# The last up unit of MLP quarter 0 with seven products instead of eight

## The chip, the cores and the metric

The kernel runs on one core of a Trainium2 chip. The metric is the device time of one execution in microseconds (us), the median of a few executions. TensorE is called PE here, VectorE DVE, ScalarE ACT, GpSimd POOL and the DMA-issuing SyncE SP; PSUM is the memory that PE writes its sums to, in banks of 128 partitions x 512 float32.

## The reference, cut to what matters

Two layers of a decoder trunk with 512 tokens of width 1024. Each has a token mixer and then the MLP, which is the part at hand:

```
h2 = modulate(rmsnorm(x))                 # 512 tokens x 1024
u  = square(relu(h2 @ w_up))              # 1024 -> 4096
x  = x + gate2 * (u @ w_down)             # 4096 -> 1024
```

All in float32.

## The kernel before

**Number format.** PE multiplies in a reduced float32 format, so each operand is split into a high part and the low rest (`h_hi`, `h_lo`, `w_hi`, `w_lo`), and each product is three matmuls: high x high, high x low, low x high. ACT makes high parts (a copy with rounding), POOL the low parts of weights, DVE the low parts of activations.

**Tiling.** Weights come in units of 1024 x 256 (1 MB), one DMA each from SP's queue into one of two slots of `w_raw`; a unit's load waits until POOL has finished with the unit two places before. The MLP of a layer is four quarters f = 0..3; each has four up units (j = 0..3, giving the u tiles 0..7 of 128 rows) and four down units (j = 4..7, named DOWN + d). A *plain* unit is 2 halves x 8 tiles x 3 matmuls of 512 columns, 48 in all, into the two banks `proj`.

**Seven products.** A *seven* unit cuts weight and activation into 2 x 2 blocks and makes seven half-size products instead of eight (Strassen's way): 7 x 4 block pairs x 3 matmuls of 256 columns, 84 in all. It needs sums of blocks: of the weights (`third`, the block A21 in place, and two of `sums_24`, on DVE; split by `seven_split` steps 0 to 4 on ACT; lowered by POOL and by `low_sums` on DVE) and of the activations, T1 to T4 (`sum_t`, `split_t`, `low_t` for the up units, which need sums of h; `sum_tu`, `split_tu`, `low_tu` for the down units, which need sums of u). PE makes the products in the order 1, 5, (4 of the unit before), 6, 3, 2, 7; so product 4 of a unit runs inside the next one. The seven results gather in four banks: the two `chain_bank`s (`att` 0 and 1), `FIRST_TILE` (`att` 2) and `FIFTH` (`att` 3).

**Which units.** Before, seven products are made by the up units of quarters 1 to 3 and the down units 1 to 3 of quarters 0 to 2: 21 of a layer's 32 MLP units. In quarter 0 all four up units are plain. While PE works on them, DVE makes the sums of h and T1 to T4 once for the whole layer; ACT squares each u tile as its half unit ends (`up`, lines L1039 relu, L1044 square, L1047 copy for the sums of u, L1048 high part) and splits weights (L585) and T1 to T4 (L963); three of the four `low_t` are put later, into the units DOWN + 2 and DOWN + 3 and the first unit of quarter 1.

**Order and waits.** Each engine runs a list in the program's order; the lists meet only in counting semaphores. The lines that the steps touch: ACT L603, L606, L608, L613, L611 are `seven_split` 0, 1, 2, 4, 3; DVE L2196 `sum_h`, L2208 `sum_t`, L2213 `low_t`, L2222/L2223 `sum_weights_13`, L2230/L2233 `sum_weights_24`, L2239 `low_sums`, L2245 and L2373 low part of a u tile, L2262 `sum_tu`, L2287 `join_22`; PE L1244 `half_unit`, L1567 `half_product`; POOL L508 to L524 `seven_low`.

Of the kernel before, what the change touches and what calls it, by code (L numbers as in the profile page):

```python
# [13 lines left out]
KT = D // P  # L14
# [24 lines left out]
MLP = MIX + 4  # L39
# [50 lines left out]
SEVEN_UNITS = ([8 * f + m for f in range(1, QUARTERS) for m in range(DOWN)]  # L90
# [6 lines left out]
def is_seven(unit):  # L97

    return unit - MLP in SEVEN_RANK

# [40 lines left out]
def hybrid_trunk(nc, x, c, norm_mix_g, w_in, w_ret_out, w_sb_out, w_mix_out, norm_mlp_g,  # L141
# [7 lines left out]
    with ctx:  # L149
# [136 lines left out]
        def first_u(k):  # L286

            return att[:, (4, 0, 2, 0)[k // 2] + k % 2, :]

        def sums_24(j):  # L290

            return (proj[:, :, :] if 1 <= j < DOWN else att[:, 4:6, :]).rearrange("p a (i n) -> p a i n", i=PAIRS)
# [252 lines left out]
        def _(act):  # L545
# [51 lines left out]
            def seven_split(layer, f, j, which):  # L597

                s, slot = j % 2, 2 * (j % 2)
                q = seven(layer, f, j)  # L600
                if which == 0:
                    act.wait_ge(raw_in[s], 16 * (layer * LAYER_PAIRS + 4 * f + (MLP + j) // 2 + 1))
                    ins = act.activation(w_hi[:, slot, :, :], w_raw[:, s, :, 0:P], ACT.Copy)  # L603
                elif which == 1:
                    act.wait_ge(sums_made, 4 * q + 2)
                    ins = act.activation(wx_hi[:, 0, :, :], raw_block(s)[:, A21, :, :], ACT.Copy)  # L606
                elif which == 2:
                    ins = act.activation(w_hi[:, slot + 1, 0:KT:2, :], third, ACT.Copy)  # L608
                elif which == 3:
                    act.wait_ge(sums_made, 4 * q + 4)  # L610
                    ins = act.activation(wx_hi[:, 1:3, :, :], sums_24(j), ACT.Copy)  # L611
# [137 lines left out]
            for layer in range(DEPTH):  # L749
# [234 lines left out]
                def seven_unit(pair, f, j):  # L984

                    q, up = seven(layer, f, j), j < DOWN
                    after_up, after_seven = 1 <= j < DOWN, j != DOWN + 1
# [8 lines left out]
                    if after_seven:  # L996
                        act.wait_ge(made[7], q)
                    else:
                        products(pair, MLP + DOWN, 1)
# [112 lines left out]
        def _(pe):  # L1112
# [301 lines left out]
            for layer in range(DEPTH):  # L1414
# [198 lines left out]
                def seven_unit(pair, f, j):  # L1613
# [3 lines left out]
                    if j == DOWN + 1 and f == 0:  # L1617
                        pe.wait_ge(tu_made, 4 * (PAIRS * (QUARTERS - 1) * layer + PAIRS))
                    if j >= 2 and j != DOWN + 1 and j != DOWN + 2:
                        tile_read(f, j - 2, 1)  # L1620
                    elif j == 0:
                        tile_read(f - 1, DOWN + 2, 1)
                    elif j == 1:
                        tile_read(f - 1, DOWN + 3, 1)
                    elif f > 0:
                        tile_read(f, j - 3, 1)
# [4 lines left out]
                    if q > 0:  # L1631
                        pe.wait_ge(joined_12, q)
                    half_product(5, wx, in_extra(0), t_block(up, T1), FIFTH, True, False)
                    if j == 0:
                        fourth(pair - 4, f - 1, DOWN + 3)
                    elif j != DOWN + 1:
# [9 lines left out]
                    elif j != DOWN + 1:  # L1646
                        tile_read(f, j - 1, 0)
                    elif f > 0:
# [7 lines left out]
                def quarter(pair, f):  # L1656
                    for m in range(DOWN):
                        if m == f == 0:
                            normed_unit(2 * layer + 1, pair, MLP, at_mlp)
                        elif f == 0:  # L1660
                            whole_unit(pair, MLP + m, h_hi, h_lo)
                        else:
                            seven_unit(pair, f, m)
                    for m in range(4 if f < QUARTERS - 1 else 2 if layer < DEPTH - 1 else 3):
# [3 lines left out]
                        for half in range(2):  # L1668
# [3 lines left out]
                                      (lambda: fourth(pair, f, DOWN - 1)) if begins and f > 0 else None, 2)  # L1672
# [24 lines left out]
        def _(dve):  # L1697
# [281 lines left out]
            for layer in range(DEPTH):  # L1979
# [246 lines left out]
                def sum_weights_24(f, j):  # L2226
# [3 lines left out]
                    dve.tensor_tensor(sums_24(j)[:, 0, :, :], block[:, A21, :, :], block[:, A11, :, :],  # L2230
                                      ALU.subtract).then_inc(sums_made, 1)
                    dve.wait_ge(sums_made, 4 * q + 3)
                    dve.tensor_tensor(sums_24(j)[:, 1, :, :], block[:, A12, :, :], sums_24(j)[:, 0, :, :],  # L2233
                                      ALU.subtract).then_inc(sums_made, 1)

                def low_sums(f, j):

                    dve.wait_ge(seven_hi, 5 * seven(layer, f, j) + 5)
                    dve.tensor_tensor(wx_lo[:, 1:3, :, :], sums_24(j), wx_hi[:, 1:3, :, :],  # L2239
# [32 lines left out]
                def square_first(f, m):  # L2272

                    dve.wait_ge(u_relued, 2 * (4 * ((QUARTERS - 1) * layer + f - 1) + m) + 1)
                    dve.tensor_tensor(u_bank(0), relu_t[:, 0, :], FIRST_TILE, ALU.mult).then_inc(u_ready, 1)

                def square_second(f, m):

                    q = seven(layer, f, m)
                    dve.wait_ge(u_relued, 2 * (4 * ((QUARTERS - 1) * layer + f - 1) + m) + 2)  # L2280
# [35 lines left out]
                def seven_unit(f, j):  # L2316
# [3 lines left out]
                    before_seven, after_up = is_seven(MLP + 8 * nf + nj), 1 <= j < DOWN  # L2320
                    before = (f, j - 1) if j > 0 else (f - 1, 7)
                    after_down = not after_up and j != DOWN + 1
# [4 lines left out]
                    if j != DOWN + 1:  # L2327
# [12 lines left out]
                    if f == 0 and j >= DOWN + 2:  # L2340
                        low_t(j - DOWN - 1)
                    elif f == 1 and j == 0:
                        low_t(T4)
# [10 lines left out]

                def up(f):
                    for m in range(DOWN):
                        if f > 0:
                            seven_unit(f, m)
                            continue
                        for half in range(2):  # L2360
                            k = 2 * m + half
                            if m == 1:
                                sum_h(2 * half)
                                sum_h(2 * half + 1)
                            elif m == 2:
                                sum_t(2 * half)
                                sum_t(2 * half + 1)
                            elif k == KT - 1:
                                sum_weights_13(0, DOWN + 1)
                                low_t(T1)  # L2370
                                sum_weights_24(0, DOWN + 1)
                            dve.wait_ge(u_half, KT * 4 * layer + k + 1)
                            dve.tensor_tensor(y_lo[:, k, :], first_u(k), y_hi[:, k, :], ALU.subtract).then_inc(u_split, 1)  # L2373
                            for i in {5: (0, 1), 6: (2,), 7: (3,)}.get(k, ()):
                                dve.wait_ge(b12_copied, PAIRS * (QUARTERS - 1) * layer + i + 1)
                                for which in range(4):
                                    sum_tu(0, i, which, first_u(2 * i + (which > T1)))

                def down(pair, f):
                    if f > 0:  # L2380
# [81 lines left out]
```

## Time and profile before

| | |
|---|---|
| median of 3 runs | 2265.54 us (2265.51 to 2265.58) |
| the profiled execution | 2265.47 us, of which the profile's span is 2263.7 us |
| PE busy | 2242.4 us, 99% of the span |
| DVE, ACT, POOL busy | 1420.3, 1065.4, 1294.7 us |
| up unit 3 of quarter 0 in layer 0 | 842.00 to 852.88 us of the span |

Times in the timeline are from the start of the span. A row names the start, the duration, the engine and the line, and in brackets idle time just before it with what ended it. Matmuls overlap in the pipeline: each row's duration is longer than the distance to the next one, so stretches of PE work are read from start to start. DVE and ACT rows overlap a little too.

### The profile page before, as it was taken

How to read it: one execution, taken by the hardware profiler on the slowest of the kernel's cores; microseconds unless marked ns; L12 is line 12 of the kernel's file. 1: busy time of each engine (PE TensorE's matmuls, PEld its weight loads, DVE VectorE, ACT ScalarE, POOL GpSimd, SP SyncE). 2: the span in 40 equal slices, each digit the busy share in tenths (PEclk: the TensorE clock that was granted, in tenths of full speed). 3: DMA queues.
4: the chain of work that ended last, by engine and by line, in shares of the span. 5: the costliest groups of instructions: out<-in, count | busy, mean ns of one | idle time of the engine just before them, and what ended most of it. 6: DMA issues, size and time to landing. Idle time of an engine off the chain costs nothing.

```text
span 2263.7 us, 32969 instructions
## 1 busy us (share of the span) xinstructions
PE 2242.4 (99%) x13072; PEld 1940.2 (86%) x13072; DVE 1420.3 (63%) x1967; ACT 1065.4 (47%) x1463; POOL 1294.7 (57%) x1574
## 2 busy tenths in 40 slices
PE   7999999999999999999999999999999999999999
PEld 5888888888888889999988888888888789899998
DVE  5776668546663368878576767441666524798873
ACT  4332233256676265655433323232666843655652
POOL 4554554544454568878555455454444444798783
PEclk9999999999999999999999999999999999999999
DMA  9444544422222322333334544222222222233232
GB/s 303 140 154 155 164 137 149 131 75 75 75 75 80 107 75 94 112 113 94 122 120 152 166 131 154 79 93 93 76 75 70 71 87 91 85 115 99 95 111 75
DMA packets 242106, 252.81 MB, mean 112 GB/s; under 512 B 3984, under 2 KB 237600, under 8 KB 241952
## 3 DMA queue, kind: packets, MB, share of 16 engines
q1 hardware_dynamic: 240272, 247.00, 33.5%
q10 hardware_dynamic: 1680, 3.70, 0.6%
q8 instruction: 104, 1.70, 0.3%
q14 instruction: 50, 0.41, 0.1%
HBM read 248.59 MB, written 2.10 MB: 111 GB/s over the span
## 4 chain that ended last, share of the span: by engine, by line
PE 95%; DVE 2%; ACT 1%; POOL 1%; issue 0%; DMA 0%; SPq 0%; DVEq 0%; ACTq 0%
PE proj L1244 45%; PE att L1567 18%; PE proj L1267 6%; PE proj L1301 4%; PE att L1284 4%; PE proj L1284 4%; PE att L1457 2%; PE att L1507 2%; PE att L1332 2%; PE proj L1332 2%; PE att L1517 1%; PE att L1495 1%; PE att L1439 1%; PE proj L1406 1%; PE att L1470 1%; PE proj L1172 1%
## 5 line engine op out<-in xcount | busy, mean ns | idle before, releaser
L539 POOL TENSOR_TENSOR w_lo<-w_raw,w_hi 128x256 fp32r<-128x256 f32 x1136 | 918.4, 843 | 856.6 <-ACT w_hi L585 719.0
L1244 PE MATMUL proj<-h_hi,w_hi 128*128 128x512 f32 x1024 | 405.5, 396 | 0.0
L1244 PE MATMUL proj<-h_hi,w_lo 128*128 128x512 f32 x1024 | 399.4, 390 | 0.0
L1244 PE MATMUL proj<-h_lo,w_hi 128*128 128x512 f32 x1024 | 398.8, 389 | 0.0
L585 ACT ACTIVATE w_hi<-w_raw 128x1024 fp32r<-128x1024 f32 (+1 forms) x264 | 266.0, 1016 | 229.0 <-PE proj L1244 104.3
L1244 PEld LDWEIGHTS proj<-h_hi,w_lo 128*128 128x128 f32 x1024 | 192.2, 188 | 41.0
L1244 PEld LDWEIGHTS proj<-h_hi,w_hi 128*128 128x128 f32 x1024 | 192.3, 188 | 40.3 <-issue 1.6
L1244 PEld LDWEIGHTS proj<-h_lo,w_hi 128*128 128x128 f32 x1024 | 192.5, 188 | 37.8
L508 POOL TENSOR_TENSOR w_lo<-w_raw,w_hi 128x256 fp32r<-128x256 f32 x168 | 165.4, 1015 | 70.9 <-ACT w_hi L603 70.9
L1244 PE MATMUL proj<-y_hi,w_hi 128*128 128x512 f32 x496 | 193.1, 389 | 0.0
L1244 PE MATMUL proj<-y_lo,w_hi 128*128 128x512 f32 x496 | 193.1, 389 | 0.0
L1244 PE MATMUL proj<-y_hi,w_lo 128*128 128x512 f32 x496 | 192.9, 389 | 0.0
L1739 DVE SCALAR_TENSOR_TENSOR slab<-slab,c_act 128x256 f32<-128x256 f32 x280 | 176.4, 630 | 9.9
L594 ACT ACTIVATE w_hi<-w_raw 128x512 fp32r<-128x512 f32 x64 | 36.9, 625 | 199.5 <-PE proj L1284 130.9
L1244 PEld LDWEIGHTS proj<-y_hi,w_lo 128*128 128x128 f32 x496 | 93.1, 188 | 19.3
L1244 PEld LDWEIGHTS proj<-y_hi,w_hi 128*128 128x128 f32 x496 | 93.1, 188 | 19.1
L1244 PEld LDWEIGHTS proj<-y_lo,w_hi 128*128 128x128 f32 x496 | 93.1, 188 | 18.9
L2103 DVE TENSOR_TENSOR_SCAN slab<-slab,work 128x1280 f32<-128x1280 f32 x32 | 91.4, 2857 | 1.1
L2101 DVE SCALAR_TENSOR_TENSOR work<-att,work 128x1280 f32<-128x1280 f32 x32 | 47.6, 1487 | 60.9 <-ACT work L865 60.9
L2111 DVE TENSOR_TENSOR work<-att,slab 128x1280 f32<-128x1280 f32 x32 | 47.7, 1492 | 51.4 <-PE att L1507 51.4
L828 ACT ACTIVATE work<-proj 128x512 f32<-128x512 f32 x32 | 19.1, 598 | 122.4 <-PE proj L1244 122.4
L513 POOL TENSOR_TENSOR wx_lo<-w_raw,wx_hi 128x256 fp32r<-128x256 f32 x84 | 75.3, 916 | 0.6
(376 smaller groups left out, 5937.3 us busy)
## 6 DMA issues: line engine op xcount, KB each, us to landing
w_raw<-in_w_in SPq DMA_DIRECT2D x88, 1024.0 KB, 5.1
slab<-in_w_ada SPq DMA_DIRECT2D x42, 1024.0 KB, 6.3
w_raw<-in_w_up SPq DMA_DIRECT2D x32, 1024.0 KB, 5.4
w_raw<-in_w_down SPq DMA_DIRECT2D x32, 1024.0 KB, 5.1
w_raw<-in_w_ret_out SPq DMA_DIRECT2D x16, 1024.0 KB, 5.1
w_raw<-in_w_sb_out SPq DMA_DIRECT2D x8, 1024.0 KB, 5.1
w_raw<-in_w_mix_out SPq DMA_DIRECT2D x8, 1024.0 KB, 5.1
ya<-in_x SPq DMA_DIRECT2D x1, 2048.0 KB, 8.1
```

The source lines that it names most:

```text
L508: ins = pool.tensor_tensor(w_lo[:, 2 * s, k:k + 2, :], w_raw[:, s, k:k + 2, 0:P], w_hi[:, 2 * s, k:k + 2, :], ALU.subtract)
L513: ins = pool.tensor_tensor(wx_lo[:, 0, i:i + 2, :], second[:, i:i + 2, :], wx_hi[:, 0, i:i + 2, :], ALU.subtract)
L539: ins = pool.tensor_tensor(w_lo[:, slot, k:k + 2, :], w_raw[:, s, k:k + 2, P * j:P * (j + 1)], w_hi[:, slot, k:k + 2, :], ALU.subtract)
L585: ins = act.activation(w_hi[:, 2 * s + j, ks, :], w_raw[:, s, ks, P * j:P * (j + 1)], ACT.Copy)
L1244: last = pe.matmul(proj[:, j, :], w[:, slot, k, :], a[:, k, :], start=k == 0 and n == 0, stop=k == KT - 1 and n == 2)
L1267: last = pe.matmul(first_bank if j == 0 and first_bank is not None else proj[:, j, :], w[:, slot, k, :], a[:, k, :], start=k == 0 and n == ...
L1284: last = pe.matmul(v_of(t).rearrange("p (a n) -> p a n", a=4), a[:, k, t * P:(t + 1) * P], w[:, :, k, :], start=k == 0 and n == 0, stop=k ...
L1301: last = pe.matmul(proj[:, t // 2, UNIT * (t % 2):UNIT * (t % 2 + 1)].rearrange("p (a n) -> p a n", a=2), a[:, k, t * P:(t + 1) * P], w[:, ...
L1332: last = pe.matmul(dst, w[:, slot, k, :], a[:, k, HALVES[t]], start=k == 0 and i == 0, stop=k == KT - 1 and i == 2)
L1567: last = pe.matmul(bank, w[b][at(i)], rows[a](i), start=begins and i == j == 0, stop=ends and i == PAIRS - 1 and j == 2, skip_group_check= ...
L1739: ins = dve.scalar_tensor_tensor(acc, raw[:, k, :], c_act[:, k:k + 1], acc, ALU.mult, ALU.add)
L2103: own.link(dve.tensor_tensor_scan(logits[:, a, ::-1], carry_t[:, ::-1], terms[:, a, ::-1], 0.0, ALU.mult, ALU.add))
```

## The change

In each layer up unit 3 of quarter 0 becomes a seven unit (22 of 32). Everything that it needs is pulled ahead into the time of up units 0 to 2: on DVE a new list `first_up` with the sums of h, T1 to T4, the weight sums of unit 3, all four `low_t` and the sums of the first six u tiles; on ACT `split_t` and `seven_split` of unit 3 between the u tiles 3 and 5. The u tiles 6 and 7 come out of the seven products as in later quarters, and `down` of quarter 0 takes the order of the later quarters. `sums_24` of this unit lie in `att` 2 and 3, so PE waits for `low_sums` ahead of product 5, which writes `att` 3; in the other seven units that wait stands ahead of product 6. The u tiles 4 and 5 take the banks of tiles 0 and 1.

The diff, cut: left out are the new arguments of `sums_24`, the counters `up_seven` and conditions that only say in general form what was said by number.

```diff
-SEVEN_UNITS = ([8 * f + m for f in range(1, QUARTERS) for m in range(DOWN)]
+SEVEN_UNITS = ([DOWN - 1] + [8 * f + m for f in range(1, QUARTERS) for m in range(DOWN)]
                + [8 * f + DOWN + d for f in range(QUARTERS - 1) for d in (1, 2, 3)])
...
-            return att[:, (4, 0, 2, 0)[k // 2] + k % 2, :]
+            return att[:, (4, 0, 4)[k // 2] + k % 2, :]
...
-            return (proj[:, :, :] if 1 <= j < DOWN else att[:, 4:6, :]).rearrange(...)
+            return (att[:, 2:4, :] if f == 0 and j < DOWN else proj[:, :, :] if 1 <= j < DOWN else att[:, 4:6, :]).rearrange(...)
...
 # ACT: up
-                            if k == 6:
-                                act.wait_ge(tu_made, 4 * (PAIRS * (QUARTERS - 1) * layer + 2))
+                            if k == 4:
+                                act.wait_ge(tu_made, 4 * (PAIRS * (QUARTERS - 1) * layer + 1))
...
-                            if m < 3:
-                                split_weights(pair, MLP + m + 2, half)
-                            if m >= 2:
-                                split_t(2 * (m - 2) + half)
+                            if m == 0:
+                                split_weights(pair, MLP + 2, half)
+                            elif k == 3:
+                                seven_split(layer, 0, 3, 0)
+                                split_t(T1)
+                                split_t(T2)
+                                split_t(T3)
+                                split_t(T4)
+                            elif k == 4:
+                                for which in (1, 2, 4):
+                                    seven_split(layer, 0, 3, which)
+                            elif k == 5:
+                                seven_split(layer, 0, 3, 3)
...
 # ACT: down
-                    if f > 0:
-                        high_u(f, KT - 2)
-                        act.wait_ge(made[7], q)
-                        seven_split(layer, f, DOWN + 1, 0)
-                        relu_second(q - 1)
-                        high_u(f, KT - 1)
-                    else:
-                        seven_split(layer, f, DOWN + 1, 0)
-                        act.wait_ge(t_made, 4 * (layer + 1))
+                    high_u(f, KT - 2)
+                    act.wait_ge(made[7], q)
+                    seven_split(layer, f, DOWN + 1, 0)
+                    relu_second(q - 1)
+                    high_u(f, KT - 1)
...
 # PE: seven_unit
+                    if f == 0 and j == DOWN - 1:
+                        pe.wait_ge(tu_made, 4 * (PAIRS * (QUARTERS - 1) * layer + 2))
...
+                    if f == 0 and j == DOWN - 1:
+                        pe.wait_ge(sums_lo, q + 1)
                     half_product(5, wx, in_extra(0), t_block(up, T1), FIFTH, True, False)
...
 # PE: quarter, the first down unit
-                                      (lambda: fourth(pair, f, DOWN - 1)) if begins and f > 0 else None, 2)
+                                      (lambda: fourth(pair, f, DOWN - 1)) if begins else None, 2)
...
 # DVE: seven_unit
-                    if f == 0 and j >= DOWN + 2:
-                        low_t(j - DOWN - 1)
-                    elif f == 1 and j == 0:
-                        low_t(T4)
...
+                def first_up():
+
+                    dve.wait_ge(h_ready, NORM_STEPS * (2 * layer + 2))
+                    for i in range(PAIRS):
+                        sum_h(i)
+                    first_low_u(0)
+                    sum_t(T1)
+                    first_low_u(1)
+                    sum_t(T2)
+                    sum_t(T3)
+                    first_low_u(2)
+                    sum_t(T4)
+                    first_pairs(0)
+                    sum_weights_13(0, 3)
+                    first_low_u(3)
+                    first_pairs(1)
+                    sum_weights_24(0, 3)
+                    low_t(T1)
+                    low_t(T2)
+                    first_low_u(4)
+                    low_sums(0, 3)
+                    low_t(T3)
+                    first_low_u(5)
+                    first_pairs(2)
+                    low_t(T4)
+                    seven_unit(0, 3)
...
 # DVE: down
-                    if f > 0:
-                        square_first(f, 3)
-                        join_22(seven(layer, f, 3))
-                        sum_weights_13(f, DOWN + 1)
-                        first_of_u(f, 3)
-                        square_second(f, 3)
-                        second_of_u(f, 3)
-                        sum_weights_24(f, DOWN + 1)
+                    square_first(f, 3)
+                    join_22(seven(layer, f, 3))
+                    sum_weights_13(f, DOWN + 1)
+                    first_of_u(f, 3)
+                    square_second(f, 3)
+                    second_of_u(f, 3)
+                    sum_weights_24(f, DOWN + 1)
```

`first_pairs(i)` makes the four u sums of tiles 2i and 2i + 1 (L2262), and `first_low_u(k)` the low part of u tile k (L2373); before, both stood in DVE's loop over the u tiles.

## Rows read from the trace of the kernel before

**Rows 1.** The page: busy us (share of the span) and instructions of each engine
```profile
PE 2242.4 (99%) x13072; PEld 1940.2 (86%) x13072; DVE 1420.3 (63%) x1967; ACT 1065.4 (47%) x1463; POOL 1294.7 (57%) x1574
```

**Rows 2.** Timeline of PE, layer 0, quarter 0: first matmuls of units
```profile
842.00 0.39 PE L1244 MATMUL proj<-h_hi,w_hi 128*128 128x512 f32 x1
...
852.88 0.39 PE L1244 MATMUL proj<-y_hi,w_hi 128*128 128x512 f32 x1
...
863.76 0.28 PE L1567 MATMUL att<-y_hi,w_hi 128*128 128x256 f32 x1
...
872.39 0.28 PE L1567 MATMUL att<-y_hi,w_hi 128*128 128x256 f32 x1
...
875.68 0.36 PE L1567 MATMUL att<-tu_hi,w_hi 128*128 128x256 f32 x1 [0.24 <-DVE att L2287]
...
882.95 0.28 PE L1567 MATMUL att<-y_hi,w_hi 128*128 128x256 f32 x1
...
893.02 0.28 PE L1567 MATMUL att<-h_hi,w_hi 128*128 128x256 f32 x1
```

**Rows 3.** Timeline of PE, layer 0, quarter 1: down units 0 to 2
```profile
933.37 0.40 PE L1244 MATMUL proj<-y_hi,w_hi 128*128 128x512 f32 x1
...
939.75 0.39 PE L1244 MATMUL proj<-y_hi,w_hi 128*128 128x512 f32 x1
...
945.87 0.28 PE L1567 MATMUL att<-y_hi,w_hi 128*128 128x256 f32 x1
...
954.50 0.28 PE L1567 MATMUL att<-y_hi,w_hi 128*128 128x256 f32 x1
...
964.86 0.28 PE L1567 MATMUL att<-y_hi,w_hi 128*128 128x256 f32 x1
```

**Rows 4.** Timeline of ACT, layer 0, quarter 0
```profile
833.08 1.05 ACT L585 ACTIVATE w_hi<-w_raw 128x1024 fp32r<-128x1024 f32 x1
...
842.20 0.60 ACT L1039 ACTIVATE work<-proj 128x512 f32<-128x512 f32 x1 [1.41 <-PE proj L1244]
...
843.46 0.60 ACT L1048 ACTIVATE y_hi<-att 128x512 fp32r<-128x512 f32 x1
843.96 1.05 ACT L585 ACTIVATE w_hi<-w_raw 128x1024 fp32r<-128x1024 f32 x1
...
880.26 1.02 ACT L611 ACTIVATE wx_hi<-att 128x1024 fp32r<-128x1024 f32 x1 [1.01 <-PE att L1567]
```

**Rows 5.** Timeline of DVE, layer 0, quarters 0 and 1
```profile
817.78 0.48 DVE L1884 SCALAR_TENSOR_TENSOR h_lo<-att,n_shift,h_hi 128x256 fp32r<-128x256 f32 x1 [0.16 <-ACT h_hi L689]
...
844.10 0.69 DVE L2373 TENSOR_TENSOR y_lo<-att,y_hi 128x512 fp32r<-128x512 f32 x1 [1.67 <-ACT y_hi L1048]
...
862.43 1.21 DVE L2239 TENSOR_TENSOR wx_lo<-att,wx_hi 128x1024 fp32r<-128x1024 f32 x1
...
875.12 0.41 DVE L2287 TENSOR_TENSOR att<-ada_rows,att 128x256 f32<-128x256 f32 x1
...
938.51 0.69 DVE L2245 TENSOR_TENSOR y_lo<-att,y_hi 128x512 fp32r<-128x512 f32 x1 [0.67 <-ACT y_hi L976]
```

**Rows 6.** Timeline of ACT, layer 1, quarter 0
```profile
1952.56 0.60 ACT L1039 ACTIVATE work<-proj 128x512 f32<-128x512 f32 x1 [1.41 <-PE proj L1244]
```

**Rows 7.** DVE groups by line and shape, 806 to 910 us (busy us, mean ns)
```profile
L2223 DVE TENSOR_TENSOR w_raw<-w_raw 128x512 f32<-128x512 f32 x6 | 6.8, 1133 | 0.0
...
L2196 DVE TENSOR_TENSOR ya<-h_hi,h_lo 128x1024 f32<-128x1024 f32 x4 | 6.4, 1640 | 0.0
...
L2373 DVE TENSOR_TENSOR y_lo<-att,y_hi 128x512 fp32r<-128x512 f32 x8 | 5.5, 690 | 12.1 <-ACT y_hi L1048 12.1
...
L2262 DVE TENSOR_TENSOR work<-att,work 128x256 f32<-128x256 f32 x8 | 3.0, 419 | 0.1
```

**Rows 8.** Windows (busy us per engine, then granted clock, DMA share, GB/s)
```profile
0.00:20.00 20.00, 8.74 (x66) 6.62 (x66) 7.61 (x17) 9.96 (x16) 5.62 (x18) 1.00 0.93 323
```

**Rows 9.** Timeline of PE near the kernel's start
```profile
17.30 1.07 PE L1138 MATMUL att<-slab,work 128*32 128x256 f32 x16 [2.54 <-ACT x_T L572]
```

More of the change, by code:

```diff
@@ L99, in is_seven, with up_seven @@
     return unit - MLP in SEVEN_RANK
+UP_RANK = {unit: rank for rank, unit in enumerate(sorted(u for u in SEVEN_UNITS if u % 8 < DOWN))}
+def up_seven(layer, f, m):
+    return len(UP_RANK) * layer + UP_RANK[8 * f + m]
 def seven(layer, f, j):
@@ L286, in first_u, with sums_24 @@
         def first_u(k):
-            return att[:, (4, 0, 2, 0)[k // 2] + k % 2, :]
-        def sums_24(j):
-            return (proj[:, :, :] if 1 <= j < DOWN else att[:, 4:6, :]).rearrange("p a (i n) -> p a i n", i=PAIRS)
+            return att[:, (4, 0, 4)[k // 2] + k % 2, :]
+        def sums_24(f, j):
+            return (att[:, 2:4, :] if f == 0 and j < DOWN else proj[:, :, :] if 1 <= j < DOWN else att[:, 4:6, :]).rearrange("p a (i n) -> p a i n", i=PAIRS)
         def rstd_of(t):
@@ L610, in seven_split @@
                     act.wait_ge(sums_made, 4 * q + 4)
-                    ins = act.activation(wx_hi[:, 1:3, :, :], sums_24(j), ACT.Copy)
+                    ins = act.activation(wx_hi[:, 1:3, :, :], sums_24(f, j), ACT.Copy)
                 else:
@@ L986, in seven_unit @@
                     q, up = seven(layer, f, j), j < DOWN
-                    after_up, after_seven = 1 <= j < DOWN, j != DOWN + 1
+                    after_seven = is_seven(MLP + 8 * f + j - 1)
+                    after_up = after_seven and 1 <= j < DOWN
                     def ahead(which):
@@ L998, in seven_unit @@
                     else:
-                        products(pair, MLP + DOWN, 1)
+                        products(pair, MLP + j - 1, 1)
                     ahead(0)
@@ L1032, in up @@
                     for m in range(DOWN):
-                        if f > 0:
+                        if is_seven(MLP + 8 * f + m):
                             seven_unit(pair, f, m)
@@ L1601, in wait_t @@
                         pe.wait_ge(tu_ready, 4 * ((QUARTERS - 1) * layer + f) + which + 1)
-                    elif f == 1 and j == 0:
+                    elif f == 0 and j == DOWN - 1:
                         pe.wait_ge(t_ready, 4 * layer + which + 1)
@@ L1616, in seven_unit @@
                     pe.wait_ge(seven_lo, 3 * q + 1)
-                    if j == DOWN + 1 and f == 0:
-                        pe.wait_ge(tu_made, 4 * (PAIRS * (QUARTERS - 1) * layer + PAIRS))
-                    if j >= 2 and j != DOWN + 1 and j != DOWN + 2:
-                        tile_read(f, j - 2, 1)
[L1621 to L1626, printed above, removed]
+                    if f == 0 and j == DOWN - 1:
+                        pe.wait_ge(tu_made, 4 * (PAIRS * (QUARTERS - 1) * layer + 2))
+                    elif j in (0, 1):
+                        tile_read(f - 1, DOWN + 2 + j, 1)
+                    elif j == DOWN + 1 or j == DOWN + 2:
+                        if f > 0 or j == DOWN + 2:
+                            tile_read(f, j - 3, 1)
+                    else:
+                        tile_read(f, j - 2, 1)
                     half_product(1, wide, in_slot(2 * s, 0), block_of(up, 0, 0), chain_bank(q), True, False)
@@ L1635, in seven_unit @@
                         fourth(pair - 4, f - 1, DOWN + 3)
-                    elif j != DOWN + 1:
+                    elif is_seven(MLP + 8 * f + j - 1):
                         fourth(pair, f, j - 1)
@@ L1645, in seven_unit @@
                         tile_read(f - 1, DOWN + 3, 0)
-                    elif j != DOWN + 1:
+                    elif is_seven(MLP + 8 * f + j - 1):
                         tile_read(f, j - 1, 0)
-                    elif f > 0:
+                    elif j == DOWN + 1:
                         tile_read(f, DOWN - 1, 0)
@@ L2319, in seven_unit @@
                     nf, nj = f + (j + 1) // 8, (j + 1) % 8
-                    before_seven, after_up = is_seven(MLP + 8 * nf + nj), 1 <= j < DOWN
+                    before_seven, after_seven = is_seven(MLP + 8 * nf + nj), is_seven(MLP + 8 * f + j - 1)
                     before = (f, j - 1) if j > 0 else (f - 1, 7)
-                    after_down = not after_up and j != DOWN + 1
+                    after_up = after_seven and 1 <= j < DOWN
+                    after_down = after_seven and not after_up
                     if after_up:
@@ L2326, in seven_unit @@
                         add_tile(*before, 0)
-                    if j != DOWN + 1:
+                    if after_seven:
                         join_22(q - 1)
@@ L2353, in seven_unit, with first_pairs, first_low_u @@
                         low_sums(nf, nj)
+                def first_pairs(*pairs):
+                    for i in pairs:
+                        dve.wait_ge(b12_copied, PAIRS * (QUARTERS - 1) * layer + i + 1)
+                        for which in range(4):
+                            sum_tu(0, i, which, first_u(2 * i + (which > T1)))
+                def first_low_u(k):
+                    dve.wait_ge(u_half, KT * 4 * layer + k + 1)
+                    dve.tensor_tensor(y_lo[:, k, :], first_u(k), y_hi[:, k, :], ALU.subtract).then_inc(u_split, 1)
@@ L2355, in up @@
                 def up(f):
-                    for m in range(DOWN):
-                        if f > 0:
+                    if f == 0:
+                        first_up()
+                    else:
+                        for m in range(DOWN):
                             seven_unit(f, m)
[L2359 to L2377, printed above, removed]
```

18 lines of the change are left out of this document (8 added, 10 removed).

## The prediction

> **What bounds the kernel now.** I read the engines' busy shares first: PE is busy for 99% of the span [rows 1]. So a change is worth what it does to PE's list: matmul time removed, minus any new wait on PE. Then I read PE's timeline in quarter 0, start to start, since its durations overlap. The reader is to see there that the units stand end to end: up unit 3 runs from 842.00 to 852.88, down unit 0 to 863.76, the seven unit DOWN + 1 (six products, its fourth comes later) to 872.39, DOWN + 2 to 882.95, DOWN + 3 to 893.02 [rows 2]. The one bracket is the wait at 875.68 on DVE's `join_22`. Third come the lists of ACT and DVE around 842, because the new unit's operands come from there and now have to be ready 10 us earlier than anything asked of them before.
>
> **The matmuls removed and added.** A plain unit is 10.88 us (852.88 - 842.00), 0.227 for each of 48 matmuls. A seven unit that waits for nothing is 10.07 (893.02 - 882.95), 0.120 for each of 84; so one product of 12 is 1.44, and six are 8.63, as DOWN + 1 shows (872.39 - 863.76) [rows 2]. The swap looks like -0.81 us. But the fourth product now sits inside down unit 0, and quarter 1 shows what that really takes: 933.37 to 945.87, 12.50 us, where 10.88 + 1.44 = 12.32 [rows 3]. So up unit 3 and down unit 0 together go from 21.76 to 8.63 + 12.50 = 21.13: **-0.63 us a layer** without waits.
>
> The rows decide this term against a rule. The Trainium skill ("TensorE: Matmul & The Clock Gate", section "Back-to-back issue gap") gives a gap of columns / 2.4 + 2.5 ns: 215.8 ns for 512 columns and 109.2 for 256, both below the 227 and 120 here. By that estimate the units would be 10.36 and 9.17, a gain of 1.19 in place of 0.81, and the forecast would be 0.8 us lower over both layers. The rows have the same shapes and operands and settle it, so the rule gets no chance of its own.
>
> **The new wait on PE: `low_sums` ahead of product 5.** This is the term that decides. PE reaches up unit 3 at 842.00 and has product 1 to do, so it wants product 5 at 843.44. Product 5 needs `low_sums` (0, 3), which needs `seven_split` step 3, and ACT's list puts that step behind the whole handling of u tile 5, and u tile 5 is the result of the half unit that ends at 842.00. So the chain can't start before PE has started unit 3. Link by link from the rows: ACT's relu of tile 5 starts at 842.20, its high part at 843.46, ACT's next instruction at 843.96 [rows 4]; that one is now `seven_split` 3 (L611), 1.02 us [rows 4], so it ends at 844.98. From the end of ACT's high part (843.46 + 0.60 = 844.06) to DVE's low part (844.10) the hop is 0.04; `low_sums` takes 1.21 [rows 5]: 845.02 to 846.23. From the end of DVE's `join_22` (875.12 + 0.41 = 875.53) to the matmul that waited for it (875.68) the hop is 0.15 [rows 2, 5]. Product 5 starts at 846.38, **2.94 us late**. Nothing is queued on PE that could go ahead of it: products 6, 3, 2, 7, down unit 0 and all behind them move by the same amount. In layer 1 the same ACT instruction again starts 1.41 us after the one before it ended [rows 6], so I take the same delay there.
>
> **Can the wait be longer?** Three lists feed it.
> - ACT before tile 5. From 833.08 it now has `seven_split` 0 and four `split_t` at the 1.05 of a 1024-wide copy [rows 4], 5.25; then tile 4, four instructions of at most 0.60, and three half-wide splits, which I estimate at half of 1.05 plus 0.1 each, 1.9: by plain durations it ends at 842.6, against 842.20. Rows overlap by 0.1 (843.46 + 0.60 against 843.96), 12 of them, so rather at 841.4: hidden, at worst 0.4 late.
> - DVE before `low_sums`. From the last `h_lo` (817.78 + 0.48 = 818.26 [rows 5]) it has 10 instructions of 1024 columns at 1.64, 4 weight sums at 1.13, 5 low parts at 0.69 and 8 u sums at 0.42 [rows 7]: 27.7 us by plain durations, 846.0, that is 0.9 behind the 845.02 at which ACT is ready. The rows overlap (0.1 each, 27 of them: -2.7), so 843.3 is what I take: hidden under ACT's chain by 1.7 us. If the overlap were lost, the wait is 0.9 longer.
> - POOL's low parts of unit 3 start with `seven_split` 0 (834) and have 8 us until product 1; the second part starts after `seven_split` 1 (about 840.5) and has until 846.4. I cost them at nothing; the cover is the same wait.
>
> SP loads unit 5 only when POOL has done unit 3, some 8 us later than before; it is next asked for by DVE's `down` at about 855, so I cost that at nothing too.
>
> **After the wait.** The tiles u6 and u7 now come from PE through ACT and DVE while down unit 0 runs, as in quarter 1. There the low part of tile 7 ends at 938.51 + 0.69 = 939.20 and the matmul that reads it starts at 939.75 [rows 3, 5]: 0.55 to spare. I take it as hidden; if it isn't, it is some tenths a layer. The three `low_t` leave DVE's list in the units DOWN + 2, DOWN + 3 and the first of quarter 1, where PE waits for none of them. `down` takes quarter 1's order, so DOWN + 2 should take quarter 1's 10.36 (964.86 - 954.50 [rows 3]) in place of 10.56 (882.95 - 872.39 [rows 2]): **-0.20 us a layer**, from 0 to -0.49 (10.56 against the 10.07 without a wait).
>
> **Sum.** Per layer -0.63 + 2.94 - 0.20 = +2.11; two layers +4.22. The profiled execution took 2265.47 (span 2263.7 and 1.8 around it), 0.07 under the median; 2265.47 + 4.22 = **2269.7 us**, +0.18% of the median. 0.2%, about what a measurement of this kernel can tell from no change, is 4.53 us, so the forecast lies just inside it.
>
> **Rivals.**
> - *The wait is hidden (faster side).* If `wx_lo` were ready by 843.44, the change would give -0.83 a layer: 2263.8 us. For it: PE waits for DVE at one place of this stage only. Against it: the chain of rows 4 and 5 begins with PE's own end of the half unit before and is 4 us long, with 1.44 of cover. It decides only if `seven_split` 3 doesn't wait for tile 5. Chance 0.07.
> - *DVE's list decides (slower side).* DVE comes to `low_sums` later than 845.02: from 0.16 us late per layer on, the time is over 0.2% above before; at the bound of 0.9 it is +6.0, 2271.5 us. For it: DVE has no gap any more from 818 on, and its two-input instructions are long, 1.64, while POOL works. Against it: the overlap of its rows. Chance 0.12.
> - *The handover to down unit 0 waits.* Tile 7, or POOL's low part of down unit 0 (whose high part ACT now makes only after `seven_split` 3, near 846, with PE there at 853.6), comes later than in quarter 1. At 0.4 a layer: 2270.5 us. Chance 0.11.
> - *The clock falls.* The new idle gap as the timeline shows it, from the modelled end of product 1 (843.32 + 0.28) to 846.38, is 2.8 us. A gap nearly as long stands in this trace: 2.54 us ahead of 17.30 [rows 9], and the granted clock of that stretch reads 1.00 [rows 8], the 2.4 GHz level. If the clock fell to 1.2 GHz for only one product of each layer, that is +1.44 a layer: 2272.6 us; for all five, +7.2 a layer. The Trainium skill (the same page, "HAM oscillation — how this bites in real kernels") says that PE idle between bursts of matmuls can bring the clock back to half rate. No row here shows the lower level. Chance 0.04.
>
> **How the numbers follow.** The forecast's own case, a wait of about 2.9 us in each layer, has 0.66, and reaches from 2269.1 (DOWN + 2 without any wait, -0.6) to 2270.3 (another 0.3 per layer). Its upper end crosses 2270.07; I give 0.13 of its 0.66 to beyond. Slower by over 0.2%: 0.13 + 0.12 + 0.04 and most of the handover's 0.11, together 0.37. Faster by over 0.2% would need more than the whole gain without any wait (-1.7): 0.01. Within: 0.62. The range leaves out the hidden wait (0.07), the clock (0.04) and the far ends of the others: 2268.6 to 2271.3.
>
> **What would show it.** In the profile after: a bracket of about 2.8 us on PE L1567 at the first matmul of product 5, near 846.4 and again near 1959, ended by DVE's `low_sums`; ACT's L611 just behind tile 5's L1048, and DVE idle ahead of `low_sums` (if DVE has no idle there, DVE's list decides). DOWN + 1 begins about 2.3 us later than 863.76. Granted clock 1.00 throughout. The prediction is wrong if product 5 follows product 1 without a gap, or if a second bracket stands in down unit 0.

## The result and the profile after

The kernel after took **2272.53 us**, median of 8 runs (2271.91 to 2274.49); the kernel before took 2265.68 in 8 runs on the same chip (2265.51 to 2266.26). The ratio is 1.003, with an interval of 1.0021 to 1.0039: slower by over 0.2%, and above the forecast range. The profiled execution took 2271.91 with a span of 2270.2, against 2265.47 and 2263.7 before.

Line numbers have moved: the matmuls of a seven unit are at L1579 (L1567 before), those of a plain unit at L1256, ACT's `seven_split` 3 at L618, DVE's `low_sums` at L2252.

First PE's waits, longest totals first (line, releaser, us in total, times, longest):

```profile
PE att L1130 <- DMA decay_t<-in_final_g: 7.7, 1, 7.7
PE att L1579 <- DVE wx_lo L2252: 5.6, 2, 2.8
```

There is one new wait on PE, twice 2.79 us, ended by DVE's `low_sums`; the wait for `join_22` [rows 2] no longer shows as a bracket. Its place in layer 0, in PE's timeline (start, duration; idle before and its releaser in the bracket):

```profile
842.29 0.28 PE L1579 MATMUL att<-h_hi,w_hi 128*128 128x256 f32 x1
...
843.60 0.28 PE L1579 MATMUL att<-h_hi,w_lo 128*128 128x256 f32 x1
846.67 0.55 PE L1579 MATMUL att<-t_hi,wx_hi 128*128 128x256 f32 x1 [2.79 <-DVE wx_lo L2252]
847.02 0.42 PE L1579 MATMUL att<-t_lo,wx_hi 128*128 128x256 f32 x1
847.24 0.41 PE L1579 MATMUL att<-t_hi,wx_lo 128*128 128x256 f32 x1
...
849.37 0.35 PE L1579 MATMUL att<-t_hi,wx_hi 128*128 128x256 f32 x1
849.55 0.28 PE L1579 MATMUL att<-t_lo,wx_hi 128*128 128x256 f32 x1
...
855.18 0.40 PE L1256 MATMUL proj<-y_hi,w_hi 128*128 128x512 f32 x1
...
867.67 0.28 PE L1579 MATMUL att<-y_hi,w_hi 128*128 128x256 f32 x1
...
876.30 0.28 PE L1579 MATMUL att<-y_hi,w_hi 128*128 128x256 f32 x1
...
886.67 0.28 PE L1579 MATMUL att<-y_hi,w_hi 128*128 128x256 f32 x1
```

Unit 3 starts at 842.29, so product 5 was due at 843.73 and came at 846.67, 2.94 late. Now read the starts behind it: 847.02 to 847.24 is 0.22, and product 5's 12 matmuls take 2.70 (846.67 to 849.37) where product 1's took 1.44. From 849.55 on the step is 0.12 again. The windows of the same stretch say why (us, then busy time of PE, PEld, DVE, ACT and POOL, granted clock, DMA share, GB/s):

```profile
842.30:846.60 4.30, 1.58 (x13) 1.38 (x11) 1.30 (x2) 3.93 (x6) 3.04 (x5) 0.94 0.08 15
846.60:849.30 2.70, 2.63 (x12) 2.66 (x13) 2.67 (x4) 0.00 (x0) 2.70 (x3) 0.50 0.98 343
849.30:855.00 5.70, 5.70 (x49) 5.70 (x48) 2.73 (x6) 1.90 (x4) 3.71 (x6) 0.98 0.04 13
855.00:868.00 13.00, 13.00 (x66) 10.88 (x66) 11.49 (x17) 9.84 (x15) 9.46 (x10) 1.00 0.25 83
```

The granted clock is 0.50 there, the 1.2 GHz level, and back at 2.4 GHz behind it. Finer windows show that it fell while PE was still idle:

```profile
845.00:846.00 1.00, 0.00 (x0) 0.00 (x0) 0.70 (x1) 1.00 (x2) 0.03 (x1) 1.00 0.00 0
846.00:846.60 0.60, 0.00 (x0) 0.00 (x0) 0.60 (x2) 0.48 (x2) 0.31 (x1) 0.56 0.58 109
```

A mean of 0.56 over 0.6 us puts the fall near 846.07, about 2.2 us after product 1's last matmul ended (843.60 + 0.28). The DMA share of 0.98 behind the gap is a second suspect for the slow matmuls; the first experiment parts the two. Layer 1 has the same bracket and no fall, with the transfers there too (PE's timeline, then a window with a share of 1.01):

```profile
1960.44 0.36 PE L1579 MATMUL att<-t_hi,wx_hi 128*128 128x256 f32 x1 [2.79 <-DVE wx_lo L2252]
1960.63 0.28 PE L1579 MATMUL att<-t_lo,wx_hi 128*128 128x256 f32 x1
1960.75 0.28 PE L1579 MATMUL att<-t_hi,wx_lo 128*128 128x256 f32 x1
```

```profile
1960.44:1963.20 2.76, 2.76 (x23) 2.76 (x24) 2.73 (x5) 1.05 (x2) 2.76 (x4) 1.00 1.01 349
```

Its steps are 0.12, and the clock is 1.00. The chain that ends the wait, from ACT's and from DVE's timeline in layer 0 (before: [rows 4, 5]):

```profile
842.49 0.60 ACT L1047 ACTIVATE work<-proj 128x512 f32<-128x512 f32 x1 [0.70 <-PE proj L1256]
843.12 0.60 ACT L1051 ACTIVATE att<-work 128x512 f32<-128x512 f32 x1
843.75 0.60 ACT L1055 ACTIVATE y_hi<-att 128x512 fp32r<-128x512 f32 x1
844.25 1.02 ACT L618 ACTIVATE wx_hi<-att 128x1024 fp32r<-128x1024 f32 x1
```

```profile
845.30 1.23 DVE L2252 TENSOR_TENSOR wx_lo<-att,wx_hi 128x1024 fp32r<-128x1024 f32 x1 [4.34 <-ACT wx_hi L618]
```

DVE was idle for 4.34 us ahead of `low_sums`: DVE's list was not what was late.

**The sum.** Unit 3 and down unit 0 take 25.38 in layer 0 (842.29 to 867.67) and 24.14 in layer 1 (1956.06 to 1980.20), against 21.76: +3.62 and +2.38. DOWN + 2 takes 10.37 and 10.36, against 10.56: -0.19 and -0.20. Unit 3 starts 0.29 later than before in layer 0, which is from earlier in the kernel; among the profiled executions below this start lies between 841.96 (e3) and 843.00 (e1), so the 0.29 need not be the change's. That makes 5.90, and PE's last matmul indeed starts at 2264.29 in place of 2258.39. The remaining 0.6 of the span's +6.5 lies behind PE's last matmul: ACT starts its last copy at 2265.13 and issues the last transfer at 2266.18, 1.05 later, and the span ends 4.0 after that; before, the issue was 0.77 behind the start of the copy and the end 3.7 behind the issue.

### The profile page after: what moved, and what is told of

It is laid out like the page before. It is cut to its first block, busy times and chain, and to the rows that moved or that the text cites. A ratio compares the mean times of both kernels' runs of the same rounds, so it can differ in the third digit from the quotient of the medians.

```text
span 2270.2 us, 33170 instructions
## 1 busy us (share of the span) xinstructions
PE 2243.3 (99%) x13144; PEld 1943.7 (86%) x13144; DVE 1431.5 (63%) x1987; ACT 1068.1 (47%) x1471; POOL 1292.6 (57%) x1578
## 4 chain that ended last, share of the span: by engine, by line
PE 97%; DVE 1%; ACT 1%; DMA 0%; issue 0%; SPq 0%; DVEq 0%; ACTq 0%
PE proj L1256 45%; PE att L1579 20%; PE proj L1279 6%; PE proj L1313 4%; PE att L1296 4%; PE proj L1296 4%; PE att L1469 2%; PE att L1519 2%; PE att L1344 2%; PE proj L1344 2%; PE att L1529 1%; PE att L1507 1%; PE att L1451 1%; PE proj L1418 1%; PE att L1482 1%; PE proj L1184 1%
## 5 line engine op out<-in xcount | busy, mean ns | idle before, releaser
L546 POOL TENSOR_TENSOR w_lo<-w_raw,w_hi 128x256 fp32r<-128x256 f32 x1120 | 908.4, 846 | 854.9 <-ACT w_hi L592 717.1
L1256 PE MATMUL proj<-h_hi,w_hi 128*128 128x512 f32 x992 | 393.0, 396 | 0.0
L1256 PE MATMUL proj<-h_hi,w_lo 128*128 128x512 f32 x992 | 386.9, 390 | 0.0
L1256 PE MATMUL proj<-h_lo,w_hi 128*128 128x512 f32 x992 | 386.3, 389 | 0.0
L1256 PEld LDWEIGHTS proj<-h_hi,w_lo 128*128 128x128 f32 x992 | 186.2, 188 | 39.9
L1256 PEld LDWEIGHTS proj<-h_hi,w_hi 128*128 128x128 f32 x992 | 186.3, 188 | 39.0 <-issue 1.6
L1256 PEld LDWEIGHTS proj<-h_lo,w_hi 128*128 128x128 f32 x992 | 186.5, 188 | 36.5
L515 POOL TENSOR_TENSOR w_lo<-w_raw,w_hi 128x256 fp32r<-128x256 f32 x176 | 172.0, 1009 | 74.2 <-ACT w_hi L610 74.2
L1256 PE MATMUL proj<-y_hi,w_hi 128*128 128x512 f32 x496 | 193.2, 389 | 0.0
L1256 PE MATMUL proj<-y_lo,w_hi 128*128 128x512 f32 x496 | 193.1, 389 | 0.0
L1256 PE MATMUL proj<-y_hi,w_lo 128*128 128x512 f32 x496 | 192.9, 389 | 0.0
L1256 PEld LDWEIGHTS proj<-y_hi,w_lo 128*128 128x128 f32 x496 | 93.1, 188 | 19.4
L1256 PEld LDWEIGHTS proj<-y_hi,w_hi 128*128 128x128 f32 x496 | 93.2, 188 | 18.9
L1256 PEld LDWEIGHTS proj<-y_lo,w_hi 128*128 128x128 f32 x496 | 93.2, 188 | 18.8
L531 POOL TENSOR_TENSOR w_lo<-w_raw,w_hi 128x256 fp32r<-128x256 f32 x88 | 75.0, 874 | 0.0
```

What stands on the lines that cost most here:

```text
L515: ins = pool.tensor_tensor(w_lo[:, 2 * s, k:k + 2, :], w_raw[:, s, k:k + 2, 0:P], w_hi[:, 2 * s, k:k + 2, :], ALU.subtract)
L531: ins = pool.tensor_tensor(w_lo[:, 2 * s + 1, k:k + 3:2, :], w_raw[:, s, k:k + 3:2, P:2 * P], w_hi[:, 2 * s + 1, k:k + 3:2, :], ALU.subtract)
L546: ins = pool.tensor_tensor(w_lo[:, slot, k:k + 2, :], w_raw[:, s, k:k + 2, P * j:P * (j + 1)], w_hi[:, slot, k:k + 2, :], ALU.subtract)
L1256: last = pe.matmul(proj[:, j, :], w[:, slot, k, :], a[:, k, :], start=k == 0 and n == 0, stop=k == KT - 1 and n == 2)
```

## The experiments

Theory: PE's idle gap ahead of product 5 let the clock fall in layer 0, and the gap itself comes from the place of `seven_split` 3 on ACT's list, behind u tile 5. Rivals: the matmuls of product 5 are slow through the DMA traffic of that stretch; the gap's cost lies elsewhere; something in the change other than the gap lengthens the kernel. The first four kernels ran on one chip (before: 2266.14 in 32 runs, 2265.48 to 2267.53), the second four on another (before: 2265.68 in 27 runs, 2265.41 to 2266.39). Nothing of the computation is left out in any of them; e1 adds matmuls whose result nobody reads.

**e1_fill_gap.** Ten matmuls into a free bank stand in the gap, so PE is busy while it would wait.

```diff
                     if f == 0 and j == DOWN - 1:
+                        pe.wait_ge(bank_free[0], plain(pair, MLP + DOWN) + 1)
+                        for n in range(10):
+                            pe.matmul(proj[:, 0, :], w_hi[:, 2 * s, n % 4 * 2 + 1, :], h_hi[:, n % 4 * 2 + 1, :], start=True, stop=True)
                         pe.wait_ge(sums_lo, q + 1)
```

> Ten matmuls of 512 columns into a free bank, whose results nobody reads, stand on PE between product 1 and the wait ahead of product 5 (2.27 us of the 2.94 us wait); the wait itself stays. Theory (the wait, and on top of it the clock that falls in the empty gap): product 5 starts at the same place, some 4.4 us after product 1 starts, but its 12 matmuls come 0.12 apart in both layers, granted clock 1.00 all through, and the time is the prediction's sum without the clock, 2269.9 us, 0.5 us to either side, about 2.6 under the changed kernel's median. Rival (product 5 was slow in layer 0 because the load of the next unit was landing at that moment, DMA share 0.98): its matmuls stay 0.21 apart with the gap filled, and the time stays at 2272 to 2273.

Measured: 2271.34 (2270.47 to 2272.63, 10 runs), ratio 1.0023 (1.0014 to 1.0033). PE's timeline and the windows of e1, layer 0:

```profile
844.44 2.46 PE L1647 MATMUL proj<-h_hi,w_hi 128*128 128x512 f32 x10
847.30 0.39 PE L1579 MATMUL att<-t_hi,wx_hi 128*128 128x256 f32 x1 [0.41 <-DVE wx_lo L2255]
847.52 0.28 PE L1579 MATMUL att<-t_lo,wx_hi 128*128 128x256 f32 x1
847.64 0.28 PE L1579 MATMUL att<-t_hi,wx_lo 128*128 128x256 f32 x1
```

```profile
843.00:847.20 4.20, 3.89 (x23) 3.13 (x21) 1.18 (x2) 3.93 (x6) 2.96 (x5) 1.00 0.11 23
847.20:850.00 2.80, 2.70 (x22) 2.71 (x23) 2.77 (x5) 0.96 (x2) 2.80 (x3) 1.00 0.95 333
```

The wait for `low_sums` is nearly as long as before (product 5 is 2.86 late, not 2.94), and the transfers are there too: share 0.95. But the clock stays at 1.00, and the matmuls go at 0.12. So the transfers don't slow them; what the clock cost in layer 0 of the kernel after is 25.38 against e1's 24.09 (843.00 to 867.09; in layer 1 also 24.09): **1.29 us**, or 1.24 against layer 1 of the kernel after, behind the same wait. This rests on the traces: e1 is 5.2 above its chip's kernel before, where the kernel after was 6.9 above, but the two intervals overlap, and e1's two longest runs (2272.38 and 2272.63) have a mean granted clock of 0.998 and no trace. The total was 1.4 above what I expected. In the profiled execution 1.0 of that is a later start of unit 3 (843.00 for 842.00; 0.6 of it is one wait for POOL's `w_lo`, far from the change) and 0.6 the end behind the last matmul, as in the kernel after.

**e2_split_after_tile4.** Step 3 follows steps 1, 2 and 4 directly, ahead of u tile 5.

```diff
-                                for which in (1, 2, 4):
+                                for which in (1, 2, 4, 3):
                                     seven_split(layer, 0, 3, which)
-                            elif k == 5:
-                                seven_split(layer, 0, 3, 3)
```

> One line moved: seven_split step 3 of the new unit stands on ACT behind the three other splits after u tile 4, no longer behind u tile 5. Theory (ACT's order makes the wait): step 3 ends near 842.9 by the changed kernel's timeline, low_sums near 844.2, product 5 starts near 844.35 where it could start at 843.73: a wait of 0.6 per layer in place of 2.94, no fall of the clock, time 2265.6 + 2 x (-0.83 + 0.6) = 2265.2 us. Rival (DVE's list is the limit, so that ACT's order changes little): the wait stays at over 2 us and the time at 2270 or more.

Measured: 2266.45 (2265.90 to 2266.87, 11 runs), ratio 1.0001 (0.9992 to 1.0010): 1.25 above what I expected, of which 0.5 is this chip's kernel before (2266.14, where I reckoned from 2265.6). The long wait is gone; unit 3 and down unit 0 take 21.85 in both layers, 0.09 more than before the change. Two short gaps are left:

```profile
843.89 0.36 PE L1577 MATMUL att<-t_hi,wx_hi 128*128 128x256 f32 x1 [0.23 <-DVE wx_lo L2250]
...
845.27 0.28 PE L1577 MATMUL att<-t_hi,wx_lo 128*128 128x256 f32 x1
845.60 0.36 PE L1577 MATMUL att<-t_hi,wx_hi 128*128 128x256 f32 x1
```

Product 5 is 0.39 late, and product 6 starts at 845.60 instead of 0.12 behind 845.27: the second gap I had not expected.

**e3_split_first.** Step 3 comes second, ahead of steps 2 and 4 (the counts that POOL and DVE wait for follow).

```diff
-                                for which in (1, 2, 4):
+                                for which in (1, 3, 2, 4):
                                     seven_split(layer, 0, 3, which)
-                            elif k == 5:
-                                seven_split(layer, 0, 3, 3)
```

> seven_split step 3 goes ahead of steps 2 and 4 as well (POOL's and DVE's counts follow). Theory: step 3 ends near 841.7, low_sums near 842.95, product 5 follows product 1 without a gap in both layers; the whole of the forecast's -0.83 per layer is left, 2265.6 - 1.7 = 2263.9 us. Rival (some other operand, T1 or POOL's low parts, is nearly as late): a bracket of some tenths to 1 us stays ahead of product 5, 2264.5 to 2266.

Measured: 2266.15 (2265.77 to 2267.55, 11 runs), ratio 1.0001 (0.9992 to 1.0010): 2.2 above what I expected, with the same 0.5 in it. Product 5 waits for nothing now, yet the two units take 21.84, the same as in e2. PE's and ACT's timelines of e3:

```profile
845.49 0.35 PE L1578 MATMUL att<-t_hi,wx_hi 128*128 128x256 f32 x1 [0.50 <-ACT work L1015]
```

```profile
843.53 0.60 ACT L1056 ACTIVATE y_hi<-att 128x512 fp32r<-128x512 f32 x1
844.02 1.05 ACT L593 ACTIVATE w_hi<-w_raw 128x1024 fp32r<-128x1024 f32 x1
844.97 0.38 ACT L1015 ACTIVATE work<-att 128x256 f32<-128x256 f32 x1
```

Product 6 waits for ACT's copy of product 1, and that stands behind tile 5 and the weight split of down unit 0. The copy ends at 845.35 and the matmul starts 0.14 later. In e2 the copy ended at 845.46 (845.08 + 0.38) and product 6 started 0.14 later as well: one limit in both, which the wait for `low_sums` had covered in the kernel after.

**e4_split_amid_tile5.** Step 3 stands between the relu and the square of tile 5: a gap of middle length.

```diff
+                            if k == 5:
+                                seven_split(layer, 0, 3, 3)
                             act.wait_ge(bank_free[half], plain(pair, MLP + m) + 2)
...
-                            elif k == 5:
-                                seven_split(layer, 0, 3, 3)
```

> seven_split step 3 stands after the relu of u tile 5, ahead of its square: 1.13 us earlier than in the changed kernel. Theory: product 5 waits 1.8 us in place of 2.94; the gap is shorter than those ahead of which this trace shows the clock at 1.00, so no fall; 2265.6 + 2 x (-0.83 + 1.8) = 2267.5 us. If the clock falls whatever the gap's length, in one layer or both, 2268.8 to 2270.

Measured: 2268.33 (2268.09 to 2269.65, 11 runs), ratio 1.0011 (1.0002 to 1.0019). The windows ahead of product 5 and from it on, in layer 0:

```profile
843.90:845.60 1.70, 0.20 (x2) 0.01 (x1) 1.35 (x2) 1.67 (x4) 1.35 (x2) 1.00 0.00 0
845.60:848.30 2.70, 2.68 (x22) 2.70 (x23) 2.67 (x6) 1.93 (x4) 1.94 (x3) 1.00 0.68 208
```

The bracket is 1.53 in both layers, the clock stays at 1.00, and the two units take 22.88 (842.50 to 865.38; 1953.78 to 1976.65). Here the gap costs itself and no more. All 11 runs have a mean granted clock of 0.999 or 1.000, as the kernel before has.

**e5_long_gap.** Step 3 moves one 1024-wide copy further back, behind the weight split of down unit 0.

```diff
-                            elif k == 5:
-                                seven_split(layer, 0, 3, 3)
...
                     ahead(0)
+                    if f == 0 and j == DOWN - 1:
+                        seven_split(layer, 0, 3, 3)
```

> The changed kernel with seven_split step 3 one place further back on ACT, behind the weight split of down unit 0: the wait ahead of product 5 grows by the 0.95 us of that split, from 2.94 to 3.9 per layer, the empty gap in the timeline from 2.8 to 3.7 us. Theory (an empty gap on PE lets the clock fall, and the longer it is the surer): the clock falls in both layers of the profiled execution and in every run, each time for some 1.3 us of lost time, so the time is the changed kernel's without any fall (about 2270.5) + 1.9 + 2.6 = 2275.0 us and the runs agree with each other better than those of the changed kernel did. Rival (the fall in layer 0 of the changed kernel had to do with something else in that execution): only the longer wait shows, 2272.4 us where no clock falls, 2273.7 where one does.

Measured: 2276.77 (2274.91 to 2278.63, 4 runs), ratio 1.0049 (1.0035 to 1.0063). The bracket is 3.73 in both layers, and the clock falls in both; windows of e5, two behind the gap in layer 0 and two in layer 1:

```profile
848.00:850.60 2.60, 2.33 (x12) 2.35 (x13) 2.56 (x6) 0.00 (x0) 1.85 (x2) 0.63 0.85 295
850.60:853.60 3.00, 3.00 (x22) 3.00 (x21) 1.84 (x4) 1.72 (x3) 1.33 (x2) 0.75 0.00 0
...
1963.20:1965.30 2.10, 2.01 (x9) 2.04 (x10) 2.06 (x4) 0.00 (x0) 1.67 (x1) 0.50 0.91 321
1965.30:1966.30 1.00, 1.00 (x7) 1.00 (x6) 1.00 (x4) 0.08 (x1) 0.00 (x0) 0.50 0.00 0
```

The two units take 26.57 and 27.27. Without a fall I'd put them at 24.14 + (3.88 - 2.94) = 25.1, so the falls cost about 1.5 and 2.2, not the 1.3 that I expected. Layer 1's stretch at 0.50 goes on while no transfer runs (share 0.00), a second sign against the transfers. I had expected the runs to agree better once both layers always fell; they don't (spread 3.7). They go with the mean granted clock of each run: 2274.91 at 0.998, 2276.50 and 2277.03 at 0.997, 2278.63 at 0.996.

**e7_copy_first.** e3, with the copy of product 1 ahead of the weight split of down unit 0.

```diff
-                    ahead(0)
+                    late = f == 0 and j == DOWN - 1
+                    if not late:
+                        ahead(0)
...
                     act.activation(relu_t[:, 0, 0:HALF], chain_bank(q), ACT.Copy).then_inc(first_copied, 1)
+                    if late:
+                        ahead(0)
```

> The kernel with seven_split step 3 first among the later splits, and in it the copy of product 1 goes ahead of the weight split of down unit 0 on ACT, because there PE waited for that copy ahead of product 6 (brackets of 0.50 in both layers). Theory: no bracket is left in the new unit, unit 3 and down unit 0 together take 21.2 us and not 21.84, so some 1.3 us less than that kernel, 2264.6 to 2264.9 us, under both the kernel before and the changed one. Rival (the weight split, now later, makes POOL's low part late for down unit 0, with PE there at 850.6): a wait of some tenths at the first matmul of down unit 0, 2265.5 or more.

Measured: **2264.12** (2263.70 to 2264.94, 11 runs), ratio 0.9994 (0.9985 to 1.0003). The interval reaches 1, but each of the 11 runs is below each of the 27 of the kernel before (2265.41 and up). PE's timeline in layer 0 has no bracket between these:

```profile
842.65 0.28 PE L1582 MATMUL att<-h_hi,w_hi 128*128 128x256 f32 x1
...
844.08 0.28 PE L1582 MATMUL att<-t_hi,wx_hi 128*128 128x256 f32 x1
...
851.28 0.40 PE L1259 MATMUL proj<-y_hi,w_hi 128*128 128x512 f32 x1
...
863.77 0.28 PE L1582 MATMUL att<-y_hi,w_hi 128*128 128x256 f32 x1
```

Unit 3 takes 8.63, down unit 0 12.49, together 21.12 (21.24 in layer 1). DOWN + 2 takes 10.37, but 10.60 in layer 1, where a bracket of 0.31 for `join_22` is back. Over both layers that is 1.3 less than before, and the median is 1.6 less. So the change is worth about what its matmuls are worth once both of ACT's steps stand early enough.

**e6_before_16_more and e8_copy_first_64_more.** These ask about the 0.6 behind the last matmul: does it hang on how many instructions ACT has issued? They add 16 and 64 increments of a semaphore that nobody reads to ACT's list, near its start, in the kernel before and in e7.

```diff
+            for n in range(16):
+                act.sem_inc(pad, 1)
             act.wait_ge(vecs_ready, 1)
```

> The kernel before, with 16 semaphore increments that nobody waits for at the head of ACT's list, where ACT is idle. In all kernels built from the change the last output transfer is issued 0.37 us after ACT's last copy and the span ends 4.0 us later; before, 0.09 and 3.7. Theory (this end depends on where ACT's list stands in the pieces in which its instructions are fetched, and the change moved it): the same end appears here without any part of the change, some 0.5 us more, 2266.2 us. Rival (the end belongs to the change): 0.09 and 3.7 as before, 2265.7 us.

> The kernel before this one in the list with 64 idle semaphore increments at the head of ACT's list. Theory (the place of ACT's list decides the last 0.5 us): the last output transfer is issued within 0.1 us of ACT's last copy again and the time is some 0.5 us lower, 2264.2 us. Rival: no difference.

Measured: e6 2266.07 (2265.39 to 2268.03, 10 runs), ratio 1.0003 (0.9994 to 1.0012); e8 2263.98 (2263.89 to 2265.12, 11 runs), ratio 0.9993 (0.9984 to 1.0002). Neither moves the end. The theory is not borne out. From the start of ACT's last copy to its last issue it is 0.76 or 0.77 in the kernel before, e6, e7 and e8, and 1.04 to 1.06 in the kernel after and in e1 to e5. What sets the one or the other stays open.

## Why the prediction was wrong

- **The matmuls: right.** The forecast was -0.63 a layer; e7 has 21.12 against 21.76, -0.64, in layer 0 and -0.52 in layer 1.
- **The wait for `low_sums`: right, place, cause and size.** 2.94 late was forecast and measured, behind ACT's L618 and with DVE idle; e2 to e5 move it with that one step of ACT's list (0.39, none, 1.68, 3.9 late).
- **DOWN + 2: right.** Forecast -0.20, measured -0.19 and -0.20.
- **DVE's list, the handover, the hidden wait: refuted.** DVE was idle for 4.34 ahead of `low_sums`: its list ended near 841.0, where the prediction took 843.3. Down unit 0 has no bracket and takes 12.49, as e7's does; the wait was not hidden.
- **The step that failed is the clock: the sum has no term for it ("Granted clock 1.00 throughout"), and the rival "The clock falls" got a chance of 0.04.** The runs showed: a gap of 2.79 let the clock fall to 1.2 GHz in one layer of two, 3.73 in both, 1.53 in neither, and the same wait with PE kept busy in neither. The fall cost 1.29 us in layer 0. The prediction let one row carry nearly all the weight, a gap of 2.54 us near the kernel's start at a clock of 1.00 [rows 8, 9]. "No row here shows the lower level" holds for the rows that it put down, but the trace of the kernel before has that level behind its last matmul (2258.39 + 0.27), and the kernel after has it behind its own (2264.29 + 0.27):

```profile
2262.00:2263.00 1.00, 0.00 (x0) 0.00 (x0) 0.00 (x0) 0.00 (x0) 0.00 (x0) 0.61 0.85 332
```

```profile
2266.00:2267.00 1.00, 0.00 (x0) 0.00 (x0) 0.00 (x0) 0.00 (x0) 0.00 (x0) 0.51 0.89 356
```

The first window is the kernel before's: 0.61 puts its fall near 2262.2, about 3.6 us after PE's work ended. The second is the kernel after's: 0.51 puts it near 2266.0, about 1.5 us after. In unit 3 of layer 0 it was 2.2. So the fall came at no fixed distance from the start of the idle time, and one gap at full clock says little about the next. The rival's time of 2272.6 is close to the measured one by luck: it takes 1.44 in each layer, and the profiled execution has 1.3 in one. The Trainium skill ("TensorE: Matmul & The Clock Gate", section "HAM oscillation — how this bites in real kernels") says that a wait can throttle PE, so that the matmuls behind it start cold. Product 5 at 0.50 in layer 0 agrees; layer 1, behind the same 2.79, ran at full clock.
- **Two small terms were not in the sum either:** +0.3 ahead of unit 3 and +0.6 behind the last matmul. The profiled execution's +6.44 is 4.22 + 1.3 + 0.3 + 0.6, but for rounding. The fall alone would have given 2271.0, still inside the range, so it takes these terms too to leave it. The median lies another 0.6 above the profiled execution. Four of the eight runs took 2271.9 to 2272.1 and four 2273.0 to 2274.5; a fall in layer 1 too would fit the second group, but those runs have no trace that could place one. Their mean granted clock (0.998 in seven, 0.997 in the longest) can't tell: the profiled execution, with its single fall in a gap, reads 0.998 as well, and the mean also counts the half clock behind the last matmul, where nothing is lost.
- **Two slips in the prediction's sums changed nothing:** without overlap DVE's list ends 0.97 behind ACT, not 0.9, and 2270.07 is 0.19 a layer above the forecast, not 0.16.

What stays open: no run here shows what sets the moment at which the clock falls, and so why the same gap of 2.79 brought it in layer 0 and not in layer 1; nor what delays the last issue.

## What to carry to other kernels

When a unit is made to need operands earlier, list every instruction of the other engines that ends up behind the new due time, not only the one that is late first: `seven_split` 3 hid ACT's copy of product 1, and only with both moved (e3, then e7) did the gain appear. On a PE that is busy for 99% of the span, count an idle gap twice: its own length, and the time lost to matmuls at half the clock that can follow it (1.3 to 2.2 us here); one gap nearby at full clock doesn't exclude that. Where the gap can't be closed by reordering, shorten it or fill it: 1.53 us cost only itself here, in two layers, which is no proof for the next gap of that length.

## What the runs showed of the hardware

The clock fell at different distances from the start of the idle time: 2.2 us in the kernel after, 4.2 and 1.9 in e5's two layers, and behind the last matmul of the ten kernels anywhere from 1.5 (the kernel after and e4) to 4.2 (e7). The stretch at 1.2 GHz differs between equal gaps too. Behind 3.73 us of idle PE, layer 0 of e5 still began its first three matmuls at full speed (848.27, 848.47, 848.59) and slowed from there, while layer 1 was at 0.50 from its first one, and the two units took 0.70 longer for it (27.27 against 26.57). And the same last transfer, with the same copy ahead of it, was issued 0.77 us after the start of that copy in some kernels and 1.05 in others, though e3 (1.05) and e7 (0.76) differ only in the place of one copy on ACT's list, in layer 1 some 300 us before the end.
